# A norm's output activations one product later, pooling tiles exchanged, first weights issued later, and output products moved among the last value products

### What is the reference?

```python
def ffn_sub(x, shift, scale, gate, g, b, w1, w3, w2):
    h = modulate(x, shift, scale)
    return layer_norm(ALPHA * x + 0.5 * gate * swiglu(h, w1, w3, w2), g, b)
...
        xp = ffn_sub(xp, mp[0], mp[1], mp[2], ln_g[i, 0], ln_b[i, 0], ffn_w1[i, 0], ffn_w3[i, 0], ffn_w2[i, 0])
...
        hp = modulate(xp, mp[3], mp[4])
        if i % 2 == 0:
            yp = conv_pool_mixer(hp, cp_w_in[j], conv_w[j], conv_b[j], conv_norm_g[j], conv_norm_b[j],
                                 pool_w[j], pool_scale[j], cp_w_out[j])
        else:
...
            yp = mla_attend(qn_p, qr_p, kn_p, kr_p, v_p) @ mla_w_o[j]
        xp = layer_norm(ALPHA * xp + mp[5] * yp, ln_g[i, 1], ln_b[i, 1])
        xp = ffn_sub(xp, mp[6], mp[7], mp[8], ln_g[i, 2], ln_b[i, 2], ffn_w1[i, 1], ffn_w3[i, 1], ffn_w2[i, 1])
```

### What was edited?

It has four parts. In the heads of the second, third and fourth FFN, of the mixer and of the latents, ScalarE's outputs of a norm chunk come one product after VectorE's work on it. In the mixer the plan also runs on into the first pooling products. The pooling tiles PA and PB exchange places: PA no longer lies on the norm's scratch tiles, only its edges are cleared, ahead of the gated products, and the wait for the norm's last chunk moves from there to the pooling itself. At the start, the second and later weight tiles are issued only after the fifth adaptive product. At the end of attention, the output products of chunks 0 to 2 of the first block come between and after the last three value products, and the statistics of chunks 0 and 1 follow once the last attention outputs are out of their bank.

```diff
--- before.py
+++ after.py
@@ -203,8 +203,8 @@
 
         self.DG = self.view(go, (4, 31 * 128), BF16)
         self.CB = self.view(go + 31744, (4, 6, 286), BF16)
-        self.PB = self.view(go + 45472, (6, 271), F32)
-        self.PA = [self.view(go + 51976 + 6504 * i, (6, 271), F32) for i in range(2)]
+        self.PA = [self.view(go + 45472 + 6504 * i, (6, 271), F32) for i in range(2)]
+        self.PB = self.view(go + 58480, (6, 271), F32)
         self.CO = [self.view(o, (4, TB), F32) for o in (wo + 4 * 4096, go + 45472)]
         self.DT = self.view(wo, (4, T), BF16)
         self.PW = self.view(wo + 6 * 4096, (4, 128), BF16)
@@ -564,9 +564,15 @@
 
     EIGHT = [(), (0, 1), (2,), (3,), (4,), (5,), (6,), (7,)]
 
-    NINE = [(), (0,), (1,), (2,), (3,), (4,), (5,), (6,), (7,)]
-
-    TEN = [None, (), (0,), (1,), (2,), (3,), (4,), (5,), (6,), (7,)]
+
+    LATER = [None, (), (0,), (1,), (2,), (3,), (4,), (5,), (6,), (7,)]
+    LATER_ACT = [None, (), None, (0,), (1,), (2,), (3,), (4,), (5,), (6,), (7,)]
+
+    GATED = [None, None, (0,), (1,), (2,), (3,), (4, 5), (6,), (7,)]
+    GATED_ACT = [None, (), None, (0,), (1,), (2,), (3,), (4, 5), (6,), (7,)]
+
+    LATENT = [None, (0,), (1,), (2,), (3,), (4,), (5,), (6,), (7,)]
+    LATENT_ACT = [(), None, (0,), (1,), (2,), (3,), (4,), (5,), (6,), (7,)]
 
     FIVE = [(), (0, 1), (2, 3), (4, 5), (6, 7)]
 
@@ -574,14 +580,14 @@
         if n == 0:
             self.dve_ln_var(e, sub, tb)
         elif n < len(plan):
-            for c in plan[n]:
+            for c in plan[n] or ():
                 self.dve_ln_norm(e, sub, tb, c)
 
     def act_ln_part(self, e, sub, tb, n, plan):
         if n == plan.index(()):
             self.act_ln_std(e, sub, tb)
-        elif n and n < len(plan):
-            for c in plan[n]:
+        elif n < len(plan):
+            for c in plan[n] or ():
                 self.act_ln_out(e, sub, tb, c)
 
 
@@ -604,6 +610,8 @@
             for pair in ADA_START:
                 self.pool_ada(e, pair)
             for j in range(NSLOT):
+                if j == 1:
+                    e.wait_ge(*self.filled.at(('ada', 4)))
                 if j == JB0:
                     e.wait_ge(*self.x_in[3].at(0))
                 if j == JB0 + 2:
@@ -705,7 +713,7 @@
             e.wait_ge(*self.filled.at(('up', f, j, tb, 0)))
             e.activation(out=self.TA[i], in_=self.ps[self.bank[('up', f, j, tb, 0)]], func=AF.Silu).then_inc(*self.silu.up((f, j, tb)))
             if f:
-                self.act_ln_part(e, sub - 1, 2, n, self.TEN)
+                self.act_ln_part(e, sub - 1, 2, n, self.LATER_ACT)
             elif n in (JB0 - 2, 2 * JB0 - 2):
                 self.act_modulate_x(e, 1 if n < JB0 else 2)
             elif n >= 20 and n % 3 == 0 and n < 44:
@@ -725,7 +733,7 @@
             e.tensor_tensor(out=self.G[:, tb, j, :], in0=self.ps[self.bank[('up', f, j, tb, 1)]],
                             in1=self.TA[self.ta[('up', f, j, tb)]], op=ALU.mult).then_inc(*self.glu.up((f, j, tb)))
             if f:
-                self.dve_ln_part(e, sub - 1, 2, n, self.TEN)
+                self.dve_ln_part(e, sub - 1, 2, n, self.LATER)
             elif n in (JB0 - 2, 2 * JB0 - 2):
                 self.dve_modulate_x(e, 1 if n < JB0 else 2)
             if (f, n) in ADA_UP:
@@ -902,10 +910,11 @@
     def act_mixer(self, e):
         for n, (i, tb) in enumerate(self.UG):
             self.act_gate(e, i, tb)
-            self.act_ln_part(e, 0, 2, n, self.EIGHT)
+            self.act_ln_part(e, 0, 2, n, self.GATED_ACT)
         e.wait_ge(*self.pa_zero.at(0))
-        for gi, tb in self.HP:
+        for n, (gi, tb) in enumerate(self.HP):
             self.act_hp(e, gi, tb)
+            self.act_ln_part(e, 0, 2, 8 + n, self.GATED_ACT)
         for i, tb in self.UG_LAST:
             self.act_gate(e, i, tb)
         for gi, tb in self.HP_LAST:
@@ -983,14 +992,14 @@
         e.wait_ge(*self.acc_sq.at((0, 2, KC - 2)))
         e.memset(self.CB[:, :, :, 0:15], 0.0)
         e.memset(self.CB[:, :, :, 271:286], 0.0).then_inc(*self.cb_zero.up(0))
+        for i in range(2):
+            e.memset(self.PA[i][:, :, 0:8], 0.0)
+            o = e.memset(self.PA[i][:, :, 264:271], 0.0)
+        o.then_inc(*self.pa_zero.up(0))
         for n, (i, tb) in enumerate(self.UG):
             self.dve_cglu(e, i, tb)
-            self.dve_ln_part(e, 0, 2, n, self.EIGHT)
-
-        e.wait_ge(*self.ln_out.at((0, 2, 7)))
-        for i in range(2):
-            o = e.memset(self.PA[i], 0.0)
-        o.then_inc(*self.pa_zero.up(0))
+            self.dve_ln_part(e, 0, 2, n, self.GATED)
+        self.dve_ln_part(e, 0, 2, 8, self.GATED)
         for i, tb in self.UG_LAST:
             self.dve_cglu(e, i, tb)
         e.wait_ge(*self.cb_zero.at(0))
@@ -999,6 +1008,8 @@
             e.tensor_scalar_mul(out=self.CB[:, i, 1:4, 0:15], in0=self.CB[:, i, 0:3, 256:271], scalar1=flag).then_inc(*self.cb_halo.up((i, 0)))
             e.tensor_scalar_mul(out=self.CB[:, i, 0:3, 271:286], in0=self.CB[:, i, 1:4, 15:30], scalar1=flag).then_inc(*self.cb_halo.up((i, 1)))
         self.dve_fused(e, 2)
+
+        e.wait_ge(*self.ln_out.at((0, 2, 7)))
         for gi in range(4):
             self.dve_pooling(e, gi)
         self.dve_ln_var(e, 'conv', 0)
@@ -1138,7 +1149,7 @@
             if n == 0:
                 e.wait_ge(*self.filled.at(('ssq', 3, 2, 7)))
             e.activation(out=self.XB[c], in_=src, func=AF.Square).then_inc(*self.lat_sq.up((tb, kind, c)))
-            self.act_ln_part(e, 3, 2, n, self.NINE)
+            self.act_ln_part(e, 3, 2, n, self.LATENT_ACT)
             if kind == 'k' and c == 0:
                 self.act_mla_rms(e, tb, 'q')
             if kind == 'k' and c == 1:
@@ -1156,7 +1167,7 @@
 
     def dve_mla_latents(self, e):
         for n in range(9):
-            self.dve_ln_part(e, 3, 2, n, self.NINE)
+            self.dve_ln_part(e, 3, 2, n, self.LATENT)
             if n in (3, 4):
                 self.dve_ckv_raw(e, 0, n - 3)
         for tb in range(NTB):
@@ -1354,21 +1365,35 @@
             if g < 72:
                 for kind, x, nh in self.ahead(h, i)[1:]:
                     self.pe_ahead(e, kind, x, nh, 7)
+            else:
+
+                if g == 72:
+                    self.banks.next = 0
+                    e.wait_ge(*self.exp_done.at(70))
+                self.pe_attn_out(e, g - 72, 0)
         for n, (c, tb) in enumerate(GROUPS):
-            w = self.WM[7 + c // 2]
-            b, was = self.banks.take(('y', 4, c, tb), self.resid, (4, c, tb))
-            if n >= 5:
-                e.wait_ge(*was)
-            if c % 2 == 0 and tb == 0:
-                e.wait_ge(*self.wj_in[7 + c // 2].at('w_o'))
-            if c == 0:
-                e.wait_ge(*self.ot_in[tb].at(7))
-            for j in range(KC):
-                o = e.matmul(self.ps[b], lhsT=w[:, j, c % 2 * 128:c % 2 * 128 + 128], rhs=self.H[:, j, tb * TB:(tb + 1) * TB],
-                             start=j == 0, stop=j == KC - 1)
-            o.then_inc(*self.filled.up(('y', 4, c, tb)))
-            if n:
+            if n == 3:
+                e.wait_ge(*self.exp_done.at(71))
+                e.wait_ge(*self.o_done.at((7, 5)))
+                for k in range(2):
+                    self.pe_ln_stat(e, 4, 0, k)
+            if n >= 3:
+                self.pe_attn_out(e, c, tb)
                 self.pe_ln_stat(e, 4, GROUPS[n - 1][1], GROUPS[n - 1][0])
+
+    def pe_attn_out(self, e, c, tb):
+        w = self.WM[7 + c // 2]
+        b, was = self.banks.take(('y', 4, c, tb), self.resid, (4, c, tb))
+        if tb or c >= 5:
+            e.wait_ge(*was)
+        if c % 2 == 0 and tb == 0:
+            e.wait_ge(*self.wj_in[7 + c // 2].at('w_o'))
+        if c == 0:
+            e.wait_ge(*self.ot_in[tb].at(7))
+        for j in range(KC):
+            o = e.matmul(self.ps[b], lhsT=w[:, j, c % 2 * 128:c % 2 * 128 + 128], rhs=self.H[:, j, tb * TB:(tb + 1) * TB],
+                         start=j == 0, stop=j == KC - 1)
+        o.then_inc(*self.filled.up(('y', 4, c, tb)))
 
     def latents_left(self, e):
```

### What does the profiler show before the change?

The page is one execution under the profiler, slowest core; times in us unless marked ns, Lnnn a source line. Parts: engine busy times, 40 slices in busy tenths (PEclk is TensorE's granted clock), DMA queues, the critical chain, the costliest instruction groups (busy, mean ns, idle before and its releaser), DMA issues.

```text
span 2091.0 us, 30437 instructions; the slowest of 8 cores (2079.5 to 2091.0 us)
## 1 busy us (share of the span) xinstructions
PE 1934.8 (93%) x10606; PEld 930.5 (44%) x10799; DVE 858.8 (41%) x1323; ACT 790.2 (38%) x1185; POOL 420.2 (20%) x506
## 2 busy tenths in 40 slices
PE   2999999979899999999999999988999789999997
PEld 1444444434344444444444444434555433444446
DVE  1222225636345322236521123665777574221157
ACT  1223113442667211115521113475777485111135
POOL 1110025695000100035200004500000000000244
PEclk9999999999999999999999999998999999999999
DMA  9976643820204655632442330236777750422202
GB/s 181 190 122 112 113 84 67 143 40 1 51 9 72 102 92 90 109 75 35 78 71 41 56 56 1 48 66 122 130 134 132 132 92 12 85 49 47 42 36 87
DMA packets 162546, 167.41 MB, mean 80 GB/s; under 512 B 126360, under 2 KB 128988, under 8 KB 162144
## 3 DMA queue, kind: packets, MB, share of 16 engines
q0 software_dynamic: 31280, 119.24, 33.6%
q1 hardware_dynamic: 131120, 46.23, 10.6%
HBM read 245.79 MB, written 8.26 MB: 121 GB/s over the span
## 4 chain that ended last, share of the span: by engine, by line
PE 73%; ACT 9%; issue 6%; DMA 6%; DVE 5%; SPq 1%; POOL 0%; DVEq 0%; ACTq 0%; POOLq 0%
PE ps L666 37%; PE ps L680 21%; PE ps L816 4%; DMA big<-w 2%; ACT big L1394 2%; ACT big L559 2%; DMA big<-w_ada 1%; PE ps L795 1%; DVE big L539 1%; PE ps L829 1%; PE ps L367 1%; DVE big L542 1%; DMA big<-big 1%; PE ps L1367 1%; DMA big<-xT 1%
## 5 line engine op out<-in xcount | busy, mean ns | idle before, releaser
L666 PE MATMUL ps<-big 128*128 128x512 bf16 x4132 | 914.4, 380 | 22.5 <-ACT big L706 12.8
L666 PEld LDWEIGHTS ps<-big 128*128 128x128 bf16 x4224 | 411.2, 98 | 516.9 <-issue 32.4
L725 DVE TENSOR_TENSOR big<-ps,big 128x512 bf16<-128x512 f32 x264 | 182.3, 692 | 706.4 <-PE ps L666 625.2
L680 PE MATMUL ps<-big 128*128 128x512 bf16 (+1 forms) x2243 | 456.8, 362 | 2.4
L706 ACT ACTIVATE big<-ps 128x512 f32<-128x512 f32 x264 | 156.9, 595 | 646.1 <-PE ps L666 646.1
L680 PEld LDWEIGHTS ps<-big 128*128 128x128 bf16 x2288 | 223.0, 98 | 230.5
L650 POOL DMA_DIRECT2D big<-w x88 | 47.5, 548 | 845.0 <-PE ps L666 314.2
L597 DVE SCALAR_TENSOR_TENSOR big<-ps,big 128x512 f32<-128x512 f32 (+1 forms) x152 | 109.7, 722 | 260.0 <-PE ps L680 209.8
L542 DVE TENSOR_TENSOR big<-big 128x512 f32<-128x512 f32 (+1 forms) x164 | 150.0, 915 | 30.0 <-ACT big L526 12.8
L557 ACT ACTIVATE big<-big 128x512 bf16<-128x512 f32 x120 | 97.5, 812 | 134.3 <-DVE big L542 134.3
L480 POOL TENSOR_TENSOR big<-big 128x512 f32<-128x512 f32 (+1 forms) x78 | 103.3, 1324 | 179.3 <-DVE big L597 178.7
(11 more groups left out here) (135 smaller groups left out, 1390.8 us busy)
## 6 DMA issues: line engine op xcount, KB each, us to landing
big<-w POOLq DMA_DIRECT2D x88, 512.0 KB, 7.2
big<-w_ada POOLq DMA_DIRECT2D x72, 512.0 KB, 8.5
big<-w POOLq DMA_DIRECT2D x32, 704.0 KB, 7.1
big<-xT SPq DMA_DIRECT2D x6, 1024.0 KB, 16.7
yT<-big SPq DMA_DIRECT2D x16, 256.0 KB, 2.0
big<-cp_w_in POOLq DMA_DIRECT2D x6, 512.0 KB, 13.3
big<-cp_w_out POOLq DMA_DIRECT2D x4, 512.0 KB, 17.3
big<-w_o POOLq DMA_DIRECT2D x4, 512.0 KB, 10.6
```

The source lines that it names most:

```text
L666: o = e.matmul(self.ps[b[m]], lhsT=self.WJ[j % NSLOT][:, m, k, :], rhs=self.H[:, k, sl], start=k == 0, stop=k == KC - 1)
L680: o = e.matmul(self.ps[b][:, 0:w], lhsT=self.WC[c][:, j, :], rhs=self.G[:, min(tb, 2), j, t0:t0 + w], start=j == 0, stop=j == NJ - 1)
L725: e.tensor_tensor(out=self.G[:, tb, j, :], in0=self.ps[self.bank[('up', f, j, tb, 1)]], in1=self.TA[self.ta[('up', f, j, tb)]], op=ALU.mul ...
```

### What were the times without the change?

| | |
|---|---|
| time, median of 3 runs | 2087.54 us (2085.19 to 2090.07) |
| profiled execution, its own time | 2092.6 us |
| its span, slowest core | 2091.0 us (cores 2079.5 to 2091.0) |
| TensorE matmuls (PE) | 1934.8 us busy, 93% of the span |
| VectorE (DVE) | 858.8 us, 41% |
| ScalarE (ACT) | 790.2 us, 38% |
| GpSimd (POOL) | 420.2 us, 20% |
| TensorE in the chain that ended last | 73% of the span |

### What happened to the run time?

The edit saved 0.64% of the run time.

The change makes the kernel faster, by about half of what was forecast: 2074.14 us (2071.76 to 2074.78) against 2086.44 us for the kernel before beside it, a ratio of 0.9936 with a 95% interval of 0.9919 to 0.9953. That is 12.3 us between the medians, and 13.4 us by the ratio (9.8 to 16.9 by its interval). Executions in which half of the chip ran at a lower clock are left out, and of the run that puts the latents' plan back only two then remain, so it has a time and no interval.

What follows compares the result with a forecast made beforehand. The prediction took TensorE to bound the kernel nearly everywhere (1934.8 of 2091.0 us busy). Its terms, 15 + 8 + 3 + 4 = 30 us, of which 28 were kept, gave 2060 us, range 2048 to 2074.

Steps and rivals of the forecast that it cites:

- The FFN term: Heads of three later FFNs: up to 0.78 us gained per product as neither engine waits; 5 us each, 15 us.
- The mixer, forecast 8 us: Mixer, 391 to 489 us: pooling evacuations no longer wait for the last norm chunk and clearing; 8 of 14 us saved.
- The latents, forecast 3 us faster: Latent products: TensorE idles 8.8 us, partly for other reasons; 3 us saved.
- Attention's end, forecast 4 us: Attention's end, 9.0 us idle: three output products fill transpose waits, a new wait for first residuals appears; 4 us saved.
- The first weights issued later, forecast 0: Start of the kernel: issuing the first weights later priced at 0, since 8 adaptive tiles still lead the queue.
- the way to slower: Fourth weight tile lands some 18 us later; third block's late norm chunk stalls every stage; about 2098 us, chance 0.03.

### Why was the prediction right in direction and twice too large?

The forecast was 2060 us, a gain of 27.5 us; the kernel gained 12.3 us (13.4 by the ratio) and took 2074.14 us, where the range ended at 2074. **The main cause of the outcome: nearly the whole gain comes from the heads of the three FFNs, 15.0 us, and that part alone gives a ratio of 0.9937, against 0.9936 for the whole change. The mixer's 16.8 us were lost again a stage later, because the convolution waits 14.5 us for diagonal tap tiles that GpSimd builds; and the latents became 5.0 us longer.**

The FFN term was right by its mechanism. That the time still came out at the edge of the range was luck: two of the other terms, 8 and 3 us, brought nothing or less than nothing, and the range just reached that far. The equal ratios are not an exact match either: by the stages the FFN heads alone should be some 4 us better than the whole change, which intervals of about 4 and 5 us to either side cannot show.

- **The FFN heads, forecast 15 us: right, mechanism and size.** Before, a norm chunk's two outputs stood between two SiLUs on ScalarE and waited for VectorE's work on the same chunk, so that a product of 3.51 us took 4.29 us. With the outputs one product behind, the trace after shows the products back to back, and with this part alone the stages of the three FFNs shorten by 15.0 us.

- **The mixer, forecast 8 us: the step that failed.** The prediction read the idle time of the stretch in which TensorE waits and counted most of it as won; it did not ask what the next stage needs and when that is ready. The first half was right and even too small: the gated and pooling products take 16.8 us less (80.0 to 63.2). On the slowest cores of the two profiles 13.0 us are idle time saved, and another 4.0 us are busy time for the same 423 matmuls (84.0 to 80.0 us), at a granted clock of 0.96 to 0.97 before and 1.00 after, which the forecast had not counted. But GpSimd's 124 tap builds (a diagonal 128x128 tile for each of four channel groups and 31 taps) begin after the same norm output as before. The trace of the kernel before, on its slowest core (the builds with their first and last start, then TensorE's first product of the fourth channel group):

```profile
L770 POOL TENSOR_SCALAR big<-big x124: 594/595/2305, 411.6 to 500.1; 128x128 bf16<-128x128 bf16 x124
```

```profile
509.87 6.89 PE L816 MATMUL ps<-big 128*128 128x512 bf16 x31
```

  The last build ended at 500.7 us and the fourth group's convolution began at 509.9: the builds were 9.2 us ahead. With the products 16.8 us earlier and the builds 6.9 us slower (89.1 to 96.0 us), the wait to expect is 16.8 + 6.9 - 9.2 = 14.5 us, which is what the trace after has. The 31 matmuls after it took 8.55 us instead of 6.72, 1.8 us more: while TensorE stood idle its granted clock had fallen to 0.50, the 1.2 GHz level (length, PE, PEld, DVE, ACT, POOL with their instructions, PEclk, DMA share, GB/s):

```profile
495.00:504.00 9.00, 0.00 (x0) 0.00 (x0) 0.00 (x0) 0.00 (x0) 9.00 (x16) 0.50 0.00 0
504.00:507.00 3.00, 2.69 (x7) 1.03 (x8) 0.00 (x0) 0.00 (x0) 0.16 (x1) 0.50 0.00 0
```

  Together that is 16.3 of the 16.6 us by which the convolution stage grew. With the mixer's part alone the ratio is 1.0004 (0.9993 to 1.0014); with the whole change and a quarter of the builds left out it is 0.9872, while the kernel before does not gain by leaving them out (1.0003). So it is the builds, and not the pooling or ScalarE behind them.

- **Why the builds became slower.** The change also brings VectorE's pooling forward, onto the builds. The tap builds alone (POOL busy and count, PEclk, DMA share, GB/s), of the kernel before and then after, in stretches without and with VectorE's pooling adds:

```profile
423.00:477.00 54.00, 54.00 (x87) 0.94 0.12 24
477.00:501.00 24.00, 23.67 (x20) 1.00 0.01 2
```

```profile
435.00:459.00 24.00, 24.00 (x40) 1.00 0.01 2
459.00:489.00 30.00, 30.00 (x23) 1.00 0.00 1
489.00:504.00 15.00, 15.00 (x24) 0.67 0.00 0
```

  A build takes 0.60 to 0.62 us beside other work and 1.2 to 1.3 us beside the pooling (24 / 20 before, 30 / 23 after). Before, the builds' last 24 us fell into the pooling; after, 30 us of it fall among them, so they take longer in all. On every core the same is seen: from the first to the last start of a build pass 80.7 to 89.6 us before and 95.0 to 95.4 after. The Trainium skill, "SBUF — State Buffer", section "Who interferes with whom", says that a VectorE instruction with two inputs in that on-chip memory contends with a GpSimd instruction that reads it. The pooling's adds are of that form, and these counts agree in so far as the builds ran at half their rate. That the pooling is what slows the builds is read from where the rates change in both kernels; no run took the pooling away.

- **The latents, forecast 3 us faster: wrong in sign, 5 us slower.** The prediction counted a third of the idle time there as the same wait as in the FFNs, and did not ask what a later output does to VectorE. But the norm's chunks pass through three scratch tiles: VectorE may start chunk c when ScalarE has written out chunk c - 3. In the latents ScalarE also has copies, squares and exponentials to do and its outputs come slowly, so that an output one product later is a VectorE chunk later. VectorE's start of a chunk (L539) with such a wait, and what follows the last, in the kernel before and then after (start, us, line, and in brackets the idle time before it and what ended it):

```profile
1377.06 0.69 DVE L539 TENSOR_TENSOR big<-big 128x512 f32<-128x512 f32 x1 [0.76 <-ACT big L559]
...
1382.62 0.69 DVE L539 TENSOR_TENSOR big<-big 128x512 f32<-128x512 f32 x1 [4.07 <-ACT big L559]
```

```profile
1360.26 0.69 DVE L539 TENSOR_TENSOR big<-big 128x512 f32<-128x512 f32 x1 [0.20 <-ACT big L559]
...
1363.45 0.69 DVE L539 TENSOR_TENSOR big<-big 128x512 f32<-128x512 f32 x1 [1.70 <-ACT big L559]
...
1369.01 0.69 DVE L539 TENSOR_TENSOR big<-big 128x512 f32<-128x512 f32 x1 [4.07 <-ACT big L559]
...
1372.68 0.69 DVE L539 TENSOR_TENSOR big<-big 128x512 f32<-128x512 f32 x1 [2.18 <-ACT big L559]
...
1374.09 2.07 DVE L1180 SCALAR_TENSOR_TENSOR big<-big 128x512 bf16<-128x512 f32 x3
...
1376.68 0.68 DVE L1192 TENSOR_TENSOR big<-ps,big 64x512 f32<-64x512 f32 x1
```

  Each bracket is VectorE waiting for ScalarE's second output (L559) to free a scratch tile. They add up to 4.8 us before and 8.2 after. So the last chunk starts 26.1 us after the first latent product instead of 22.9, and only behind it, in program order, comes the rotary product (L1192) that frees the bank TensorE needs: TensorE waits 5.45 us for it, against 1.77 before, and then runs one latent product in 3.57 us instead of 1.89. That is 3.7 + 1.7 = 5.4 us on these two cores, against 5.0 for the stage on the mean of the eight. With this plan alone put back the stage takes 64.4 us, as before, and with it 69.4 to 69.5. The whole kernel with the plan put back took 2078.4 us in two executions, a ratio of 0.9930, so the time itself has not shown the 5 us. Beside the changed kernel with a quarter of the tap builds left out (2066.3 us) it is 12.1 us slower, though its convolution stage is 16.1 us longer (72.9 against 56.8); that leaves some 4 us for the latents, an estimate from few executions.

- **Attention's end, forecast 4 us: 1.4 to 2.1.** The stage went from 74.3 to 72.2 us, and to 72.5 in the runs with this part on the other chip, where those without it take 73.7 to 74.1. The products do fill waits (on one core TensorE's longest wait for a transpose went from 3.70 to 1.94 us), but a wait of 1.90 us for ScalarE's first statistics follows, and the end idles 9.0 us of 45 as before.

- **The first weights issued later, forecast 0: nothing shown.** The stretch up to the first FFN's output products went from 283.5 to 281.1 us in the two profiles, but on the other chip it is 282.1 and 282.6 with this part and 281.3 to 281.9 without.

The parts, measured one by one on the chip of the experiments, add up to 15.0 + 0 - 5.0 + 1.4 = 11.4 us, against 12.3 measured (9.8 to 16.9 by the interval of the ratio). The two profiles of the kernel before and after differ by more, 17.5 us at the last product on the mean of the cores; 2.4 us of that lie at the start and 1.9 us between the first and last scores, where no run shows an effect of the change, and the profiled execution before (2092.6 us) was slower than the timed ones beside it (2085.19 to 2090.07).

What was written as the way to slower, a fourth weight tile 18 us later that holds up the third block's input, did not come: that input's last transfer started at 53.2 us instead of 55.0. VectorE's last chunk was late in the latents, and there through the scratch tiles.

### What carries over to other kernels?

When a stage gets shorter, ask of the next one which inputs it has from engines off the critical path and how many microseconds early they were; a gain beyond that slack is lost there, however idle the engine looks over the whole span. Delaying a consumer by one step lengthens the life of every buffer that it frees, so count the buffers and look at what stands behind the producer in program order before the same trick is used in a stage with other work. A wait that two engines make for each other in every product (4.29 us for a product of 3.51) was the place to gain here: in all three FFN heads it gave about the 5 us that were counted.

### What did the runs show of the hardware?

A GpSimd multiply of a 128x128 bf16 tile took 0.60 us, and 1.2 to 1.3 us while VectorE added fp32 tiles of 1,608 to 1,620 elements per partition from the same memory; with more of VectorE's work beside them, 124 builds took 96.0 us instead of 89.1. That the adds are the cause is argued from the rates, not tested. TensorE idle for 14.5 us had its granted clock lowered (0.65 on average from 490 to 504 us, 0.50 from 495 us on), and its next 31 matmuls took 8.55 us instead of 6.72.
